# A hybrid decoder layer on one core: outer products and new states of the sample rows moved from the up-projection to behind the output projections

## The chip, the cores and the metric

The kernel runs on one core of a Trainium2 chip. The metric is the device time of one execution in microseconds; the number given is the median over runs. Engines are named as the profile does: PE is TensorE, DVE the vector engine, ACT ScalarE, POOL GpSimd, SP SyncE. SP and POOL issue the transfers that matter here (SPq and POOLq).

## The reference, cut to what matters

All arithmetic is float32. 256 prompt tokens (with 16 meta tokens in front) and 8 sample tokens go through one layer: a gated-DeltaNet branch and an RWKV-7 branch, merged by gates, an output projection, and then a product-key expert layer.

```python
# sample rows, DeltaNet branch: one step of the matrix state (8 x 4 states of 128 x 128)
S = S * jnp.exp(g)[..., None, None]
kv = jnp.einsum('bhkv,bhk->bhv', S, k)
delta = (v - kv) * beta[..., None]
S = S + k[..., :, None] * delta[..., None, :]        # the outer products and the new states
...
m = ga * (o_dn @ p['w_up_dn']) + gb * (o_rw @ p['w_up_rw'])      # up-projections
h = h + m @ p['w_out']
q = (rmsnorm(h) @ wq).reshape(T, 8, 2, 128)           # queries
s = jnp.einsum('thpc,hpnc->thpn', q, keys)            # scores
sv, si = lax.top_k(s, 16)
... candidates, top 16 of them: eidx, gates = softmax
hid = gelu(einsum('thkd,td->thk', u_tab[eidx], x))    # u rows gathered
out = einsum('thkd,thk->td', v_tab[eidx], gates * hid)  # v rows gathered
```

The new states are an output of their own (`s_dn`). Nothing later in the layer reads them; the branch's output for the sample rows is computed from the old states and `delta`.

## The kernel before, in words

**Order of the work.** Every engine has one stream written out by hand; semaphores tie them together. The line numbers are those of the kernel before. The part around the change is:

1. *Up-projection* (`pe_rest`, lines 708 to 729; DVE: lines 1037 to 1051). Sixteen steps n, eight with the RWKV weights, eight with the DeltaNet weights. In each TensorE does four matmuls of 128 x 264 into PSUM bank n % 4, and DVE multiplies by a gate (line 1041, or 1045 and the add 1047 in the second half). In steps 8 to 15 there is also `outer_product(n - 8)` on TensorE (line 702: 8 partitions x 512 columns into bank 6 or 7) and `new_states(n - 8)` on DVE (four multiply-adds of 128 x 128, line 1028). DVE lays out the right operand of the products in `spread_out(h)` (line 1020, 8 x 1024), two of them ahead and two after steps 9 and 11. SP writes the states out, one of four transfers of 512 KB each time that two products are used (`emit_sample_states`, line 535).
2. *Output projection* (`project_out`), six pieces: two for each of three tiles of tokens (128, 128, 8). DVE adds each to the residual (line 1059). After the first three come the norm of tile 0, its queries for head pair 0 and its scores, so that unit 0 can start; then the other three pieces, the norms of tiles 1 and 2, the remaining queries and scores of head pair 0, all queries and scores of head pair 1.
3. *Expert layer in 17 units.* A unit is one head of one tile of 128 tokens (units 0 to 7 tile 0, 8 to 15 tile 1; unit 16 is a half unit with the sample rows). For each: `topk(u)` on DVE writes 16 indices for each token; POOL issues 16 gathers of u rows (128 rows of 4 KB, 512 KB each) into a ring of eight buffers; DVE takes a dot product of each (`dots`, line 1146); `weights(u)` on DVE, with one tanh on ACT in its middle (`gelu`), makes the weights; TensorE multiplies the v rows, gathered into a second ring of eight, by diagonal matrices that ACT writes. A u gather waits until the dot product eight before it has freed its buffer (`u_free`), and each unit's first gather waits for its indices (`idx_ready`).

**Queues.** SP works its list in order and stops at each wait. Of the four loads of query weights (2 MB each, `wq0` to `wq3`, line 1322) wq0 is used for head pair 0, wq1 for pair 1. wq1 may go when output projection 4 is done, wq2 when the eight queries of pair 0 are done. The writes of the states stand ahead of wq0.

ACT works in order too: after the norm of tile 0 it waits for the states to be written out (`st_sent` 64), since the scores of all units (`sc_all`) lie on the memory of the states (`st`), both in region E. It then copies the queries and scores out of PSUM, and does the tanh of unit 0 (`gelu(0)`) after the third query of head pair 1.

DVE's order after the norms is half of the dots of unit 0, `topk(1)`, the other half, `weights(0)`, half of the dots of unit 1, `topk(2)`, and so on.

## Time and profile before

| | before |
|---|---|
| median of 3 runs | 1130.81 us (1130.8 to 1134.36) |
| the profiled execution | 1135.26 us |
| its span | 1133.2 us |
| PE, DVE, ACT, POOL busy | 971.0, 705.7, 262.7, 519.0 us |
| gathers (u and v), POOL | 264 + 264 of 512 KB |
| bytes moved by DMA | 334.24 MB, mean 295 GB/s |
| first gather issued | 408.90 us |

The span is the time from the first to the last instruction in the profile; the execution's own time has some 2 us around it. Busy times are shares of engines with different limits at different stages. The order of time and the waits tell which of them sets the pace where. A busy DMA share of 1 means that all sixteen DMA engines of the core are at work (it is a sum of packet times and may pass 1 a little). `bank` is PSUM, `sb_all` is all of SBUF: tiles are told apart by line and shape.

### The profile page before, as it was taken

What the parts mean: (1) busy time and instruction counts of PE and PEld (TensorE: products, weight loads), DVE (VectorE), ACT (ScalarE), POOL (GpSimd) and SP (SyncE); (2) the same over time, 40 slices, a digit from 0 to 9 for tenths busy, and PEclk for the clock granted to TensorE, in tenths of its full rate; (3) what the DMA queues carried; (4) which work ended last, traced back from release to release, by engine and by line L of the source; (5) the groups of instructions that cost most, each with busy time, mean ns of one, the idle gap of its engine ahead of it and who ended that gap; (6) DMA issues with size and microseconds to landing.
All of it is one profiled execution on the core that took longest, in us unless ns stands there. A gap on an engine that the chain in (4) does not pass through costs nothing.

```text
span 1133.2 us, 11086 instructions
## 1 busy us (share of the span) xinstructions
PE 971.0 (86%) x3667; PEld 541.1 (48%) x3667; DVE 705.7 (62%) x1868; ACT 262.7 (23%) x635; POOL 519.0 (46%) x583
## 2 busy tenths in 40 slices
PE   6999999999999999978987777777777777777787
PEld 5877688889885538634432222222222222222221
DVE  2026866972756169965676686676587577577553
ACT  2138543132340122111121111111122111111111
POOL 2000100000000036675677677777767777777763
PEclk9999989999999999989999999999999999999999
DMA  9152023553265259999999999999999999999996
GB/s 291 54 207 81 1 77 66 168 134 75 105 210 180 81 192 405 378 362 393 409 400 409 406 409 410 406 408 409 404 383 410 409 409 410 409 409 405 396 367 261
DMA packets 121638, 334.24 MB, mean 295 GB/s; under 512 B 18895, under 2 KB 36146, under 8 KB 121318
## 3 DMA queue, kind: packets, MB, share of 16 engines
q0 software_dynamic: 76032, 276.86, 62.2%
q1 hardware_dynamic: 45418, 56.63, 15.7%
q8 instruction: 30, 0.49, 0.2%
q14 instruction: 26, 0.21, 0.0%
q10 hardware_dynamic: 132, 0.04, 0.0%
HBM read 326.99 MB, written 5.74 MB: 294 GB/s over the span
## 4 chain that ended last, share of the span: by engine, by line
PE 36%; DMA 29%; DVE 18%; POOL 10%; issue 5%; ACT 1%; SPq 0%; DVEq 0%; POOLq 0%
PE bank L1426 34%; DMA sb_all<-in_peer_u,idx 21%; POOL sb_all L589 10%; DMA sb_all<-in_peer_v,idx 7%; DVE sb_all L1146 6%; DVE sb_all L1124 1%; DVE sb_all L1122 1%; DVE sb_all L1126 1%; DMA sb_all<-in_w_in 1%; ACT sb_all L1884 1%; DVE key_i L1094 1%; DVE sb_all L1087 1%; DVE key_i L1088 1%; DVE sb_all L1091 1%; DVE sb_all L1084 1%
## 5 line engine op out<-in xcount | busy, mean ns | idle before, releaser
L1426 PE MATMUL bank<-sb_all 128*128 128x512 f32 (+18 forms) x3390 | 942.1, 430 | 144.9 <-DMA sb_all<-in_peer_v,idx 136.6
L1426 PEld LDWEIGHTS bank<-sb_all 128*128 128x128 f32 (+8 forms) x3390 | 513.7, 179 | 566.8 <-DMA sb_all<-in_peer_v,idx 322.2
L1146 DVE CUSTOM_DVE_ANT_0 sb_all<-sb_all,bank 128x1024 f32<-128x1024 f32 x264 | 314.7, 1220 | 187.2 <-DMA sb_all<-in_peer_u,idx 186.9
L589 POOL DMA_INDIRECT sb_all<-in_peer_u,idx x264 | 252.4, 956 | 213.6 <-issue 159.6
L589 POOL DMA_INDIRECT sb_all<-in_peer_v,idx x264 | 252.9, 958 | 89.2 <-issue 64.1
L1884 ACT ACTIVATE sb_all<-sb_all 128x128 f32<-128x128 f32 (+9 forms) x367 | 145.0, 421 | 562.5 <-PE bank L1426 371.4
L1884 ACT ACTIVATE sb_all<-bank 128x264 f32<-128x264 f32 (+16 forms) x176 | 76.7, 454 | 291.9 <-PE bank L1426 255.6
L1416 POOL MEMSET sb_all<- 128x3456 f32 x1 | 3.0, 2987 | 126.3 <-DVE sb_all L2295 126.3
L625 POOL MEMSET sb_all<- 128x512 f32 x1 | 0.5, 524 | 117.3 <-PE bank L1426 117.3
L2174 DVE TENSOR_TENSOR sb_all<-sb_all 128x16 f32<-128x16 f32 x1 | 0.2, 177 | 64.2 <-ACT sb_all L1884 64.2
L1884 ACT ACT_TABLE_LOAD x21 | 26.9, 1283 | 7.5 <-DVE sb_all L2322 3.9
L1146 DVE DVE_READ_ACCUMULATOR2_ANT sb_all<- 128x1 f32 x264 | 21.7, 82 | 0.0
L2246 DVE SCALAR_TENSOR_TENSOR sb_all<-sb_all 128x288 f32<-128x288 f32 x36 | 16.0, 506 | 7.5 <-ACT sb_all L1884 7.5
L1418 POOL MEMSET sb_all<- 108x1024 f32 x1 | 1.0, 953 | 42.6 <-DVE sb_all L2357 42.6
L1059 DVE TENSOR_TENSOR sb_all<-sb_all,bank 128x512 f32<-128x512 f32 (+1 forms) x6 | 4.1, 683 | 25.0 <-PE bank L1426 25.0
L1124 DVE TENSOR_TENSOR sb_all<-sb_all 128x864 f32<-128x864 f32 x17 | 18.0, 1059 | 0.6
L1122 DVE TENSOR_TENSOR sb_all<-sb_all 128x864 f32<-128x864 f32 x17 | 18.0, 1059 | 0.6
L1126 DVE TENSOR_REDUCE sb_all<-sb_all 128x16 f32<-128x864 f32 x17 | 17.9, 1055 | 0.6
L1232 DVE SCALAR_TENSOR_TENSOR sb_all<-sb_all 128x1024 f32<-128x1024 f32 x8 | 10.3, 1284 | 12.7 <-DMA sb_all<-in_peer_v,idx 12.7
L1084 DVE MAX8 sb_all<-sb_all 128x8 f32<-128x128 f32 x34 | 8.2, 284 | 10.7 <-ACT sb_all L1884 10.5
L1884 ACT ACTIVATE sb_all<-bank,sb_all 96x128 f32<-96x128 f32 (+5 forms) x39 | 13.5, 422 | 4.9 <-PE bank L1426 4.9
L2406 DVE TENSOR_TENSOR sb_all<-sb_all,bank 96x256 f32<-96x256 f32 x9 | 3.8, 419 | 14.3 <-PE bank L1426 14.3
(235 smaller groups left out, 408.0 us busy)
## 6 DMA issues: line engine op xcount, KB each, us to landing
sb_all<-in_w_in SPq DMA_DIRECT2D x8, 2048.0 KB, 7.9
sb_all<-in_peer_wq SPq DMA_DIRECT2D x4, 2048.0 KB, 17.5
sb_all<-in_w_in SPq DMA_DIRECT2D x6, 1024.0 KB, 5.1
sb_all<-in_peer_u,idx POOLq DMA_INDIRECT x264, 11.0
sb_all<-in_peer_v,idx POOLq DMA_INDIRECT x264, 11.1
out<-sb_all SPq DMA_DIRECT2D x8, 512.0 KB, 4.0
sb_all<-in_w_out SPq DMA_DIRECT2D x2, 2048.0 KB, 8.5
sb_all<-in_x_prompt SPq DMA_DIRECT2D x4, 512.0 KB, 4.4
```

The source lines that it names most:

```text
L589: pool.indirect_dma_start(ring[at % 8], None, table[0], bass.IndirectOffsetOnAxis(ap=idx[:, c:c + 1], axis=0)).then_inc(landed[at % 8], 16)
L1084: k(v.max(best[:, x, 0:8], src[:, x, :]))
L1087: k(v.match_replace(curm[:, x, :], best[:, x, 0:8], src[:, x, :], NEG))
L1088: k(v.max_index(key_i[:, PT * x:PT * x + 8], best[:, x, 0:8], src[:, x, :]))
L1091: k(v.max(best[:, x, 8:16], curm[:, x, :]))
L1122: k(tt(onehot, iota.unsqueeze(1).broadcast_to([128, PT, NCAND]), row(posf, 128, PT, NCAND), ALU.is_equal))
L1124: k(tt(onehot, onehot, cidx.unsqueeze(1).broadcast_to([128, PT, NCAND]), ALU.mult))
L1126: k(v.tensor_reduce(eidf, onehot, AX, ALU.add))
L1146: v.tensor_tensor_reduce(uring[i % 8], uring[i % 8], x, 1.0, 0.0, ALU.mult, ALU.add, hdot[:, u % 2, j:j + 1]).then_inc(u_free, 1)
L1426: return nc.tensor.matmul(out, lhsT, rhs, start=start, stop=stop, **kw)
L1884: return nc.scalar.activation(out, in_, func, **kw)
L2246: step(stt(x, pre[:, f, j:j + NP], pc("conv", 12 * j + f), x, ALU.mult, ALU.add))
```

## The change

The eight outer products leave the up-projection. TensorE does products 0 and 1 behind the last output projection, the other six behind the transposes of the last two tiles and ahead of the remaining queries of head pair 0. They use banks 0 and 1 in place of 6 and 7. DVE makes the new states after the last norm: two products' worth, then two of the eight first dots of unit 0, four times over, with two spreads in between. SP writes the states out between the issue of wq0 and that of wq1. Since the states live longer, the scores of units 0 and 1 get memory of their own (`sc01`), the squares of the norm go to `xn2` in place of a scratch tile, and ACT waits for the states to be written only ahead of the second score tile (`scored(0, 1)`).

```diff
--- before.py
+++ after.py
@@ -426,12 +426,12 @@
         htok = view(T, 3, D)
         xn2 = view(C + 512, 3, D)
         xn2T = view(H, KT, NX)
-        scratch = view(I1, D)
         qT = view(G, 2, 4, NX)
         keysT = view(XN, 16, 128)
         ssc = view(I1, 2048)
         ln2row, lnfrow, xsrep = view(I2, D), view(I2 + D, D), view(I2 + 2 * D, D)
         zero512 = view(I4, 512)
+        sc01 = view(I4 + 512, 2, 256)
         sc_all = view(E, 17, 256)
         uring = [view(A + j, D) for j in (0, 1024, 2048, 6210, 7234, 3072, 4096, 5120)]
         vring = [view(W + j * D, D) for j in range(8)]
@@ -699,7 +699,7 @@
                 pe.wait_ge(spread_ready, h + 1)
                 if n >= 2:
                     pe.wait_ge(outer_used, n - 1)
-                mm(psv(6 + n % 2, 128, 4, 128), stok[0:NS, 1, 128 * h:128 * h + 128],
+                mm(psv(n % 2, 128, 4, 128), stok[0:NS, 1, 128 * h:128 * h + 128],
                    spread[h % 2][0:NS, 4 * half:4 * half + 4, :]).then_inc(outer, 1)
 
 
@@ -725,8 +725,6 @@
                 for k in range(4):
                     ins = mm(psv(n % 4, 128, NX), w[:, k, f * 128:f * 128 + 128], src[:, k, T0:NC], start=k == 0, stop=k == 3)
                 ins.then_inc(up_ready, 1)
-                if n >= 8:
-                    outer_product(n - 8)
 
             def project_out(n):
 
@@ -793,10 +791,15 @@
             scores(0, 0)
             for n in range(3, 6):
                 project_out(n)
+            pe.wait_ge(score_used, 1)
+            for n in range(2):
+                outer_product(n)
             pe.wait_ge(h_used, 4)
             turn(1, 128, 2)
             pe.wait_ge(h_used, 6)
             turn(2, NS, 4)
+            for n in range(2, 8):
+                outer_product(n)
             pe.wait_ge(xn2T_ready.sem, xn2T_ready.at(6))
             queries(0, slice(128, NX), 4, lambda q: psv(2 + q % 2, 128, NX - 128))
             scores(0, 1)
@@ -804,7 +807,7 @@
             for q in range(4):
                 query_all(1, q)
             scores_all(1)
-            pe.wait_ge(score_used, 1)
+            pe.wait_ge(outer_used, 8)
             pe.wait_ge(consts, 4)
 
             for t, (first, last) in enumerate(TILES):
@@ -848,7 +851,7 @@
             def row_root(i, n):
 
                 act.wait_ge(h_used, 2 * i + 2)
-                fn(scratch[0:n], htok[0:n, i, :], ACT.Square, accum_out=ss[0:n, i:i + 1]).then_inc(hsq, 1)
+                fn(xn2[0:n, i, :], htok[0:n, i, :], ACT.Square, accum_out=ss[0:n, i:i + 1]).then_inc(hsq, 1)
                 act.wait_ge(hsq, i + 1)
                 fn(rs[0:n, i:i + 1], ss[0:n, i:i + 1], ACT.Sqrt, scale=1.0 / D, bias=eps[0:n, 0:1]).then_inc(hroot, 1)
 
@@ -918,20 +921,20 @@
 
             row_root(0, 128)
             act.wait_ge(consts, 4)
-            act.wait_ge(st_sent, 64)
             fn(sc_all[:, 16, :], zero512[:, 0:256]).then_inc(score_free.sem, 1)
             turned(0, 128, 4)
             act.wait_ge(keys_ready.sem, keys_ready.at(4))
-            act.wait_ge(outer_used, 8)
             place_x(6, xn2[:, 0, :])
             queried(0, slice(0, 128), 0, lambda q: psv(4 * (q % 2), 128, 128))
-            scored(0, 0)
+            act.wait_ge(score, 1)
+            fn(sc01.rearrange("p u n -> p (u n)"), psv(1, 128, 512)).then_inc(score_used, 1)
             row_root(1, 128)
             row_root(2, NS)
             turned(1, 128, 2)
             turned(2, NS, 4)
             softmax_exp(0)
             queried(0, slice(128, NX), 4, lambda q: psv(2 + q % 2, 128, NX - 128))
+            act.wait_ge(st_sent, 64)
             scored(0, 1)
             scored(0, 2)
             for q in range(3):
@@ -1025,7 +1028,7 @@
                 dve.wait_ge(outer, n + 1)
                 for b in range(4):
                     m = 8 * h + 4 * half + b
-                    ins = stt(st[:, m, :], st[:, m, :], s32[0][:, m:m + 1], psv(6 + n % 2, 128, 128, at=128 * b),
+                    ins = stt(st[:, m, :], st[:, m, :], s32[0][:, m:m + 1], psv(n % 2, 128, 128, at=128 * b),
                               ALU.mult, ALU.add)
                     if b < 3:
                         step(ins)
@@ -1045,10 +1048,6 @@
                     tt(gates(f), p, gates(f), ALU.mult).then_inc(up_used, 1)
                     dve.wait_ge(up_used, n + 1)
                     tt(mm_[:, f, :], mm_[:, f, :], gates(f), ALU.add).then_inc(merged, 1)
-                if n >= 8:
-                    new_states(n - 8)
-                    if n in (9, 11):
-                        spread_out((n - 5) // 2)
 
             def residual(n):
 
@@ -1070,7 +1069,7 @@
             def topk(u):
 
                 k = Steps(dve, topk_step, u * NTOP)
-                src = sc_all[:, u, :].rearrange("p (x n) -> p x n", x=2)
+                src = (sc01 if u < 2 else sc_all)[:, u, :].rearrange("p (x n) -> p x n", x=2)
                 c, q = PT * (u % 4), u % 2
                 if u == 16:
                     dve.wait_ge(sc_sent, 16 * 16)
@@ -1206,7 +1205,12 @@
             residual(5)
             norm(1, 128)
             norm(2, NS)
-            dots(0, 0, PT // 2)
+            for n in range(8):
+                new_states(n)
+                if n in (1, 3):
+                    spread_out((n + 3) // 2)
+                if n % 2 == 1:
+                    dots(0, n - 1, n + 1)
             topk(1)
             dots(0, PT // 2, PT)
             weights(0)
@@ -1348,6 +1352,7 @@
                     emit_state_outputs(sp)
                 if name == "out1":
                     emit_norm_rows(sp)
+                if name == "wq0":
                     emit_sample_states(sp)
             emit_peer_io(sp)
```

Of SP's list, the stretch from the second output weights to the third query weights. `L535` is a write of states, `in_peer_wq` are query weights. Before:

```order
L1322 DMA sb_all<-in_w_out 128x8x512 [waits up_ready]
L539 DMA sb_all<-in_ln 128x1024 [waits branches_ready]
L540 DMA sb_all<-in_ln_f 128x1024
L535 DMA out<-sb_all 128x8x128 [waits outer_used] x4
L1322 DMA sb_all<-in_peer_wq 128x8x512 [waits up_ready]
L1322 DMA sb_all<-in_peer_wq 128x8x512 [waits h_ready]
L1322 DMA sb_all<-in_peer_wq 128x8x512 [waits query_ready] x2
```

Now:

```order
L1326 DMA sb_all<-in_w_out 128x8x512 [waits up_ready]
L539 DMA sb_all<-in_ln 128x1024 [waits branches_ready]
L540 DMA sb_all<-in_ln_f 128x1024
L1326 DMA sb_all<-in_peer_wq 128x8x512 [waits up_ready]
L535 DMA out<-sb_all 128x8x128 [waits outer_used] x4
L1326 DMA sb_all<-in_peer_wq 128x8x512 [waits h_ready]
L1326 DMA sb_all<-in_peer_wq 128x8x512 [waits query_ready] x2
```

The four writes, which wait for the new states, have moved from ahead of the first query weights to ahead of the second.

On DVE, from the norm of the last tile (8 rows) into the dots of unit 0 (`ISA` with two operands; its partner of 128x1 reads the sum out). Before:

```order
L1066 SCALAR_TENSOR_TENSOR sb_all<-sb_all 8x1024 [waits vec_step]
L1146 ISA sb_all<-sb_all,bank 128x1024 [waits u_in0,x_ready]
L1146 ISA sb_all 128x1
L1146 ISA sb_all<-sb_all,bank 128x1024 [waits u_in1]
L1146 ISA sb_all 128x1
L1146 ISA sb_all<-sb_all,bank 128x1024 [waits u_in2]
```

Now (L1031 are the new states, L1023 a spread):

```order
L1065 SCALAR_TENSOR_TENSOR sb_all<-sb_all 8x1024 [waits vec_step]
L1031 SCALAR_TENSOR_TENSOR sb_all<-sb_all,bank 128x128 [waits outer]
L1031 SCALAR_TENSOR_TENSOR sb_all<-sb_all,bank 128x128 x3
L1031 SCALAR_TENSOR_TENSOR sb_all<-sb_all,bank 128x128 [waits outer]
L1031 SCALAR_TENSOR_TENSOR sb_all<-sb_all,bank 128x128 x3
L1023 TENSOR_TENSOR sb_all<-sb_all 8x1024 [waits outer]
L1145 ISA sb_all<-sb_all,bank 128x1024 [waits u_in0,x_ready]
L1145 ISA sb_all 128x1
L1145 ISA sb_all<-sb_all,bank 128x1024 [waits u_in1]
L1145 ISA sb_all 128x1
L1031 SCALAR_TENSOR_TENSOR sb_all<-sb_all,bank 128x128 [waits outer]
```

Ahead of each pair of dots there are now two groups of new states, and ahead of the first two pairs a spread as well.

On TensorE, from the last output projection to the second query of the last two tiles (L744 are transposes of the normed tiles). Now:

```order
L1431 MATMUL bank<-sb_all 8x512 [waits w_landed0]
L1431 MATMUL bank<-sb_all 8x512 x7
L1431 MATMUL bank<-sb_all 128x512 [waits spread_ready,score_used]
L1431 MATMUL bank<-sb_all 128x512 [waits spread_ready]
L744 MATMUL bank<-sb_all 128x128 [waits xn2_ready,h_used]
L744 MATMUL bank<-sb_all 128x128 x7
L744 MATMUL bank<-sb_all 128x8 [waits xn2_ready,h_used]
L744 MATMUL bank<-sb_all 128x8 x7
L1431 MATMUL bank<-sb_all 128x512 [waits outer_used,spread_ready] x6
L1431 MATMUL bank<-sb_all 128x136 [waits query_used,w_landed2,xn2T_ready]
L1431 MATMUL bank<-sb_all 128x136 x7
L1431 MATMUL bank<-sb_all 128x136 [waits query_used,w_landed2]
```

Before, the same rows without the ones of 128x512; the six in one row stand between the transposes and the queries, and wait for the new states on DVE.

## Rows read from the trace of the kernel before

**Rows 1.** Busy time of each engine between 600 and 800 us: stretch, us, engines (instructions), granted clock, DMA share, GB/s.

```profile
600.00:800.00 200.00, 153.05 (x310) 52.33 (x309) 140.10 (x399) 32.37 (x92) 147.33 (x154) 1.00 1.02 408
```

**Rows 2.** The chain of waits near its end: start us, us, what.

```profile
1111.66 7.58 DMA sb_all<-in_peer_v,idx
```

**Rows 3.** DVE in order of time, up-projection: start us, us, line, operation, count, [idle before].

```profile
339.06 0.43 DVE L1041 TENSOR_TENSOR sb_all<-bank,sb_all 128x264 f32<-128x264 f32 x1 [1.11 <-PE bank L1426]
340.84 0.43 DVE L1041 TENSOR_TENSOR sb_all<-bank,sb_all 128x264 f32<-128x264 f32 x1 [1.35 <-PE bank L1426]
342.62 0.43 DVE L1045 TENSOR_TENSOR sb_all<-bank,sb_all 128x264 f32<-128x264 f32 x1 [1.35 <-PE bank L1426]
...
346.71 1.12 DVE L1028 SCALAR_TENSOR_TENSOR sb_all<-sb_all,bank 128x128 f32<-128x128 f32 x4
347.75 1.21 DVE L1020 TENSOR_TENSOR sb_all<-sb_all 8x1024 f32<-8x1024 f32 x1
348.88 0.41 DVE L1045 TENSOR_TENSOR sb_all<-bank,sb_all 128x264 f32<-128x264 f32 x1
...
363.84 0.43 DVE L1045 TENSOR_TENSOR sb_all<-bank,sb_all 128x264 f32<-128x264 f32 x1 [0.85 <-PE bank L1426]
```

**Rows 4.** The same view, first two residuals, last residual, and the first dot.

```profile
372.09 0.69 DVE L1059 TENSOR_TENSOR sb_all<-sb_all,bank 128x512 f32<-128x512 f32 x1 [6.07 <-PE bank L1426]
378.86 0.69 DVE L1059 TENSOR_TENSOR sb_all<-sb_all,bank 128x512 f32<-128x512 f32 x1 [6.08 <-PE bank L1426]
...
416.98 0.68 DVE L1059 TENSOR_TENSOR sb_all<-sb_all,bank 8x512 f32<-8x512 f32 x1 [6.19 <-PE bank L1426]
...
420.58 1.20 DVE L1146 CUSTOM_DVE_ANT_0 sb_all<-sb_all,bank 128x1024 f32<-128x1024 f32 x1
```

**Rows 5.** POOL in order of time: gather 0, first gather of unit 1, of unit 2.

```profile
408.90 1.13 POOL L589 DMA_INDIRECT sb_all<-in_peer_u,idx  x1 [99.14 <-issue]
...
440.46 0.94 POOL L589 DMA_INDIRECT sb_all<-in_peer_u,idx  x1 [3.53 <-DVE sb_all L1146]
...
472.08 0.94 POOL L589 DMA_INDIRECT sb_all<-in_peer_u,idx  x1 [4.67 <-DVE sb_all L1146]
```

**Rows 6.** Busy time by stretch, as in rows 1.

```profile
354.00:358.00 4.00, 4.00 (x15) 2.27 (x14) 3.11 (x8) 0.00 (x0) 0.00 (x0) 1.00 0.40 131
412.00:472.00 60.00, 54.50 (x252) 39.29 (x251) 51.42 (x147) 14.29 (x37) 36.30 (x38) 0.94 1.03 405
421.00:426.50 5.50, 5.21 (x27) 5.12 (x27) 5.50 (x11) 2.65 (x7) 3.99 (x5) 0.50 1.03 402
472.00:474.00 2.00, 2.00 (x9) 1.51 (x8) 2.00 (x5) 0.00 (x0) 1.62 (x2) 1.00 0.89 315
```

**Rows 7.** Landing times of query weights issued at 366.5, 410.1 and 432.0 us.

```profile
DMA to landing us min/median/max: 8.9/8.9/8.9
...
DMA to landing us min/median/max: 15.3/15.3/15.3
...
DMA to landing us min/median/max: 19.7/19.7/19.7
```

**Rows 8.** ScalarE in order of time: third query of pair 1, tanh, fourth query.

```profile
445.42 0.39 ACT L1884 ACTIVATE sb_all<-bank 128x264 f32<-128x264 f32 x1 [3.19 <-PE bank L1426]
448.37 0.22 ACT L1884 ACTIVATE sb_all<-sb_all 128x16 f32<-128x16 f32 x1 [2.57 <-DVE sb_all L1161]
449.00 0.39 ACT L1884 ACTIVATE sb_all<-bank 128x264 f32<-128x264 f32 x1 [0.41 <-PE bank L1426]
```

**Rows 9.** DVE in order of time: top-k 1, weights 0, first dot, top-k 2.

```profile
429.71 0.47 DVE L1084 MAX8 sb_all<-sb_all 128x8 f32<-128x128 f32 x2
...
449.05 0.24 DVE L1174 TENSOR_SCALAR sb_all<-sb_all 128x16 f32<-128x16 f32 x1
450.94 1.22 DVE L1146 CUSTOM_DVE_ANT_0 sb_all<-sb_all,bank 128x1024 f32<-128x1024 f32 x1 [1.66 <-DMA sb_all<-in_peer_u,idx]
...
461.27 0.48 DVE L1084 MAX8 sb_all<-sb_all 128x8 f32<-128x128 f32 x2
```

## The prediction

> **What bounds the kernel now.** I read the long windows first. Between 600 and 800 us the DMA engines are at a busy share of 1.02 and move 408 GB/s while the vector engine (DVE) is busy 140 of 200 us and TensorE 153 [rows 1]: the gathered expert rows set the pace. That stretch holds 154 gathers, so one gather of 512 KB takes 200 / 154 = 1.30 us of all sixteen DMA engines. The chain of waits ends in the last v gather, issued at 1111.66 us, 7.58 us before its rows are used [rows 2]. So from the moment the DMA engines saturate, the end of the run is (work left for the DMA engines) plus (time in which they lie idle). Earlier, until the first gather is issued at 408.90 us, the path is TensorE: up-projection, output projection, norm, queries, scores, top-k of unit 0 [rows 4, 5].
>
> **What the change takes off the path before the gathers.** In the second half of the up-projection one step takes 3.03 us: its eight multiplies by the gates run from 342.62 to 363.84 us, seven intervals in 21.22 us. In the first half, without an outer product, two successive steps lie 340.84 − 339.06 = 1.78 us apart [rows 3]. DVE work of a step after the change (0.43 + 0.43 us) fits into 1.78 us, so TensorE stays the bound. Seven intervals shrink by 1.25 us: −8.75 us. The last outer product used to lie between the last step and the first output projection; now TensorE waits there for the multiply and the add (0.43 us each) and the way back. Before: 363.84 us to the first residual's start at 372.09 us [rows 3, 4] is 8.25 us, of which 6.77 us (the distance to the next residual, 378.86 us) is the projection. After: about 0.95 + 6.8 = 7.8 us: −0.45 us more. All that follows, to the first gather, keeps its length: **−9.2 us**. The first gather goes to 399.7 us; the last residual, 416.98 us, to 407.8 us; the end of the third norm, 420.58 us [rows 4], to 411.4 us. The weights of that stretch come early enough: the first query weights take 8.9 us [rows 7], are asked for when the up-projection ends (357.3 us) and wanted near 378 us.
>
> **What it adds to DVE behind the norms.** Eight groups of four multiply-adds; one group occupies DVE from 346.71 to 347.75 us, 1.04 us net [rows 3]: 8.3 us. Two spreads of 8x1024, 347.75 to 348.88 us, 1.13 us each: 2.3 us. Together 10.6 us. They cost nothing in their old place, where DVE waited for TensorE anyway. In the new place DVE waits for nothing (the chain runs straight through its dots from 420.58 to 429.71 us [rows 4, 9]). TensorE can give each outer product in time: its only wait is that new states n−2 are done. So the first eight dots end at 429.71 − 9.2 + 10.6 = 431.1 us, 1.4 us later than before, and the indices of unit 1 come 1.4 us later: the gather that went out at 440.46 us [rows 5] goes at 441.9 us. The head start of 9.2 us is spent by DVE alone.
>
> **What this does to the DMA engines.** Gather 8 and the following ones need ring buffers that dots set free. After: gathers 0 to 7 as early as 399.7 us, then two per pair of dots: a pair comes every 2·1.04 + 1.13 + 2.28 = 5.5 us, with 2.6 us of gather in it. By 431.2 us fourteen gathers are out, 14·1.30 = 18.2 us, with three state writes. Before, these engines were saturated all through 412 to 472 us (share 1.03 [rows 6]). The state writes used to run beside the projections, where the engines were a third to half busy; now they compete. Between 354 and 358 us one of them is all that moves, at a share of 0.40 for 4.0 us, so one is 1.6 us of all engines [rows 6]; four are 6.5 us. Idle time after: 401.7 to 431.2 us is 29.5 us, less 18.2 and 3·1.6: 6.4 us. Balance so far: −9.2 + 6.5 + 6.4 = **+3.7 us**. The state rows are 512 bytes long. By the Trainium skill, page "DMA: Bandwidth & Descriptors", section "Specifications", transfers from 512 bytes up run at line rate; four writes would then be 4·512 KB at 408 GB/s, 5.1 us, and the sum 1.4 us less. The trace here shows 1.6 us for one, not 1.3, and it decides.
>
> **The new wait.** SyncE's queue is in order. The four state writes now stand between the issue of query weights wq0 and wq1 and wait for the new states. The last state is done one pair of dots before 431.1 us, at 428.8 us, so wq1, issued before at 410.1 us, goes out at 429.3 us. How long it takes is not in the trace for that moment. Bounds: 8.9 us (wq0, engines nearly free) and 19.7 us (wq2, issued at 432.0 us amid gathers); wq1 itself took 15.3 us beside starting gathers [rows 7], which is the nearest state. I take 15.3 plus 1.6 us for the state write ahead of it: it lands at 446.2 us. By the same page of the Trainium skill, section "Queues, rings and completion order", each engine alternates between its queues packet by packet, so 2 MB beside gathers take twice their own time. By that rule alone, 5.1 us become 10.3 us and wq1 lands some 3 us earlier than I take it; the rows show 15.3 us, latency included.
>
> Behind wq1 wait: TensorE's four queries of head pair 1, 3.58 us apart (445.42 to 449.00 us [rows 8]); it will have stood idle for some ten microseconds and then starts at the lower clock level, 1.2 GHz: before the change it waited for the norms up to 419 us, and then the granted clock was 0.50 from 421 to 426.5 us [rows 6], which costs half of 5.5 us, 2.7 us. ScalarE reads three of these queries before it does the tanh of unit 0 (448.37 us [rows 8]). New time of that tanh: 446.2 + 3·3.58 + 2.7 + 0.5 = 460.2 us. DVE has its input ready at 448.37 + 1.4 = 449.8 us and stands still until then, with the dots of unit 1 and the top-k of unit 2 behind it. The dots that ran 450.94 to 461.27 us [rows 9] run from 461.1 (460.2 + 0.9, as before from the tanh to the end of the weights, 449.29 us) to 470.2 us at DVE's own pace (9.1 us): +9.0 us. The top-k after them keeps its length; the gather at 472.08 us, the first with the indices of unit 2 [rows 5], goes at 481.1 us. In both kernels forty gathers and wq1 and wq2 are then through and the DMA engines nearly empty (before: share 0.89 at 472 to 474 us [rows 6]), so this shift is final. The balance agrees: +3.7, then about 2.5 us idle while gather 24 waits for the first dot of unit 1, and about 3 us idle before 483 us against 1 before: +8.2 us. TensorE's work on unit 0 starts 11 to 12 us later; the ring of v rows gives it about as much room, and the engines have a deep backlog there, so I cost that at nothing; if the backlog goes, it adds up to 3 us.
>
> **Sum: +9.0 us.** The profiled execution took 1135.26 us, the median of the runs is 1130.81 us; I add to the median: 1139.8 us.
>
> **Rivals.**
> 1. *wq1 lands early* (as wq0, 8.9 us). Then tanh is at 452, DVE hardly waits, and what stays is the balance, +2.6 to +3.7 us: 1134 us. For it: at 431 us the gathers queue is short. Against: six gathers are issued in the same 8 us. Chance 0.20.
> 2. *The head start survives* (other side). The mechanism: state writes fall wholly into holes of the DMA engines while DVE's dots are fed from the early gathers, and the later waits are absorbed by slack I do not see. Where nothing is left but the earlier start and the writes it is −9.2 + 6.5 = −2.7 us, 1128 us; if even the writes are hidden, 1121.6 us. It decides if the engines lie idle under 2.7 us between 401 us and saturation; I count 6.4 us in a stretch whose order is fixed by ring waits. For it: just after 472 us the engines move only 315 GB/s [rows 6], and that hole may close when the arrivals shift. Chance 0.10, of which 0.03 within 0.3%.
> 3. *More waits*: wq1 takes 19.7 us and wq2, queued right behind it, makes TensorE late for unit 0 as well, or the up-projection's step doesn't shrink: +13.4 to +16 us, 1145 us. Chance 0.12.
> 4. The forecast, +9 us: chance 0.58.
>
> **How the numbers follow.** A measurement of this kernel can tell about 0.3%, 3.4 us. Faster: 0.07 (rival 2). Same: 0.03 of rival 2, and 0.11 of rival 1, whose time lies on the bound. Slower: the rest, 0.79. The range reaches from rival 1 with the writes at line rate (+1.7 us, 1132.5) to wq1 at 19.7 us with a little of the TensorE delay (1146); it leaves out the faster cases and the end of rival 3.
>
> **What would show it.** After: gate multiplies 1.78 us apart to the last; the first gather at 399.7 us; DMA share clearly under 1 between 402 and 431 us; state writes at about 414, 419, 425 and 429 us; wq1 issued near 429 us and landing near 446 us; DVE idle for some 10 us inside the weights of unit 0, released by ScalarE; the first gather of unit 2 near 481 us, and a constant shift from there on. I am wrong if wq1 lands before 440 us, if DVE does not stand still near 450 us, or if the shift at 481 us is made up later.

## The result, and the profile after

The changed kernel takes 1146.47 us (median of 4 runs, 1145.72 to 1148.33) against 1131.66 us for the kernel before on the same chip: a ratio of 1.0121, 95% interval 1.0103 to 1.0139. The forecast was 1139.8 us in a range of 1132.5 to 1146.0, and slower with a chance of 0.79. The direction and the chain of causes came out; the size was 14.8 us and not 9.0, and the time half a microsecond beyond the range. The forecast was laid on the median of three runs, 1130.81 us; a fourth run moved the median before to 1131.66 us. On the first base the ratio gives 1144.5 us, inside the range.

The span of the profiled execution grew from 1133.2 to 1146.6 us. Executions also differ ahead of the changed place: the two spreads that stay in the up-projection start at 335.26 us before and at 336.91 us after, over all runs of this study between 333.3 and 339.1 us, with nothing changed ahead of them. So profiles are compared below from the first gather on.

The up-projection and the first output projection, on the vector engine (DVE) in order of time, after. Columns as in [rows 3]:

```profile
342.50 0.43 DVE L1044 TENSOR_TENSOR sb_all<-bank,sb_all 128x264 f32<-128x264 f32 x1 [1.35 <-PE bank L1431]
344.28 0.43 DVE L1048 TENSOR_TENSOR sb_all<-bank,sb_all 128x264 f32<-128x264 f32 x1 [1.35 <-PE bank L1431]
...
356.75 0.43 DVE L1048 TENSOR_TENSOR sb_all<-bank,sb_all 128x264 f32<-128x264 f32 x1 [0.88 <-PE bank L1431]
...
365.00 0.69 DVE L1058 TENSOR_TENSOR sb_all<-sb_all,bank 128x512 f32<-128x512 f32 x1 [7.34 <-PE bank L1431]
```

The gate multiplies stand 1.78 us apart to the last (356.75 − 344.28 = 12.47 us for seven intervals), against 3.03 us in [rows 3]. The first residual comes 8.25 us behind the last multiply (365.00 − 356.75), as long as before [rows 3, 4]: the small extra 0.45 us of the prediction did not appear.

POOL in order of time, after; [rows 5] has the same three events:

```profile
401.99 1.13 POOL L589 DMA_INDIRECT sb_all<-in_peer_u,idx  x1 [92.01 <-issue]
...
418.17 0.93 POOL L589 DMA_INDIRECT sb_all<-in_peer_u,idx  x1 [3.79 <-DVE sb_all L1145]
...
423.65 0.94 POOL L589 DMA_INDIRECT sb_all<-in_peer_u,idx  x1 [3.31 <-DVE sb_all L1145]
...
428.00 0.94 POOL L589 DMA_INDIRECT sb_all<-in_peer_u,idx  x1 [2.17 <-DVE sb_all L1145]
...
432.35 0.94 POOL L589 DMA_INDIRECT sb_all<-in_peer_u,idx  x1 [2.18 <-DVE sb_all L1145]
...
444.20 0.94 POOL L589 DMA_INDIRECT sb_all<-in_peer_u,idx  x1 [4.69 <-DVE sb_all L1145]
...
468.18 0.94 POOL L589 DMA_INDIRECT sb_all<-in_peer_u,idx  x1 [14.35 <-DVE sb_all L1145]
...
486.53 0.93 POOL L589 DMA_INDIRECT sb_all<-in_peer_u,idx  x1 [3.48 <-DVE sb_all L1145]
```

Gather 0 goes 6.9 us earlier, 8.6 us when the later start of this execution (1.65 us) is taken off. From the ninth on, the gathers come in pairs each behind a pair of dots, with 2.2 to 3.8 us of waiting between. Then unit 1 starts 3.7 us later than in [rows 5], 2.1 us with the 1.65 us off. The wait of 14.35 us at 468.18 us is new, and unit 2 starts at 486.53 us, 14.45 us later.

The query weights after (issue time in the first line of each pair, below it the time to landing), against [rows 7]:

```profile
L1326 SPq DMA_DIRECT2D sb_all<-in_peer_wq x1: 582/582/582, 431.4 to 431.4; - x1
DMA to landing us min/median/max: 20.9/20.9/20.9
...
L1326 SPq DMA_DIRECT2D sb_all<-in_peer_wq x1: 379/379/379, 438.9 to 438.9; - x1
DMA to landing us min/median/max: 27.6/27.6/27.6
```

wq1 goes out at 431.4 us and lands 20.9 us later; wq2 takes 27.6 us behind it. ScalarE (ACT) and DVE in order of time show who waits:

```profile
441.37 0.59 ACT L1889 ACTIVATE sb_all<-bank 8x512 f32<-8x512 f32 x1 [0.32 <-PE bank L1431]
458.44 0.39 ACT L1889 ACTIVATE sb_all<-bank 128x264 f32<-128x264 f32 x1 [16.48 <-PE bank L1431]
...
465.60 0.39 ACT L1889 ACTIVATE sb_all<-bank 128x264 f32<-128x264 f32 x1 [3.19 <-PE bank L1431]
465.88 0.21 ACT L1889 ACTIVATE sb_all<-sb_all 128x16 f32<-128x16 f32 x1
```
```profile
451.90 0.18 DVE L1160 TENSOR_TENSOR sb_all<-sb_all 128x16 f32<-128x16 f32 x1
...
466.12 0.18 DVE L1164 SCALAR_TENSOR_TENSOR sb_all<-sb_all 128x16 f32<-128x16 f32 x1 [13.98 <-ACT sb_all L1889]
...
466.69 1.22 DVE L1145 CUSTOM_DVE_ANT_0 sb_all<-sb_all,bank 128x1024 f32<-128x1024 f32 x1
```

The first query of pair 1 comes 16.5 us behind the last score tile, the tanh of unit 0 directly behind the third query at 465.88 us, as against 448.37 us in [rows 8], and DVE stands still for 13.98 us in the weights of unit 0. The DMA engines meanwhile (columns as in rows 1):

```profile
420.00:430.00 10.00, 8.04 (x11) 2.91 (x11) 10.00 (x27) 0.00 (x0) 3.91 (x5) 0.50 0.91 280
430.00:440.00 10.00, 9.63 (x70) 9.42 (x70) 9.69 (x48) 1.14 (x4) 5.80 (x7) 0.85 1.05 366
450.00:460.00 10.00, 7.67 (x24) 6.19 (x25) 2.04 (x8) 0.39 (x1) 2.92 (x4) 0.66 1.03 401
460.00:470.00 10.00, 9.52 (x44) 7.78 (x43) 3.81 (x8) 1.28 (x4) 1.51 (x2) 1.00 0.48 178
470.00:480.00 10.00, 8.65 (x43) 5.85 (x43) 9.83 (x42) 3.83 (x11) 7.56 (x9) 1.00 0.89 317
```

At 460 to 470 us the DMA share is 0.48, where before it was 1.03 all through 412 to 472 us [rows 6]. That is some five microseconds of the DMA engines, which bound the run from there on, gone in one hole.

### The profile page after: what moved, and what is told of

It reads as the page before. It is cut to its first block, busy times and chain, and to the rows that moved or that the text cites. A ratio compares the mean times of both kernels' runs of the same rounds, so it can differ in the third digit from the quotient of the medians.

```text
span 1146.6 us, 11089 instructions
## 1 busy us (share of the span) xinstructions
PE 975.7 (85%) x3667; PEld 547.2 (48%) x3667; DVE 705.2 (62%) x1868; ACT 262.8 (23%) x635; POOL 519.7 (45%) x583
## 4 chain that ended last, share of the span: by engine, by line
PE 41%; DMA 31%; DVE 12%; POOL 10%; issue 5%; ACT 1%; SPq 0%; DVEq 0%; POOLq 0%
PE bank L1431 39%; DMA sb_all<-in_peer_u,idx 17%; DMA sb_all<-in_peer_v,idx 10%; POOL sb_all L589 10%; DMA sb_all<-in_peer_wq 4%; DVE sb_all L1145 3%; ACT sb_all L1889 1%; DMA sb_all<-in_w_in 1%; DVE sb_all L1123 1%; DVE sb_all L1121 1%; DVE sb_all L1125 1%; DVE sb_all L1031 1%; DVE key_i L1093 0%; DVE sb_all L1086 0%; DVE key_i L1087 0%
## 5 line engine op out<-in xcount | busy, mean ns | idle before, releaser
L1431 PEld LDWEIGHTS bank<-sb_all 128*128 128x128 f32 (+9 forms) x3390 | 519.5, 181 | 576.2 <-DMA sb_all<-in_peer_v,idx 303.1
L1083 DVE MAX8 sb_all<-sb_all 128x8 f32<-128x128 f32 x34 | 8.2, 283 | 10.5 <-ACT sb_all L1889 10.5
L1164 DVE SCALAR_TENSOR_TENSOR sb_all<-sb_all 128x16 f32<-128x16 f32 (+1 forms) x17 | 3.0, 177 | 18.8 <-ACT sb_all L1889 18.8
## 6 DMA issues: line engine op xcount, KB each, us to landing
sb_all<-in_peer_wq SPq DMA_DIRECT2D x4, 2048.0 KB, 20.9
```

The lines of the kernel that those rows point to most:

```text
L1083: k(v.max(best[:, x, 0:8], src[:, x, :]))
L1431: return nc.tensor.matmul(out, lhsT, rhs, start=start, stop=stop, **kw)
```

## The experiments

All of them were compared with the kernel before on their own chip (1134.2 to 1134.7 us there). In the table "unit 2" is the time from gather 0 to the first gather of unit 2, and "rest" the time from gather 0 to the end of the span, both from the profiles (POOL's rows in order of time). Where gather 0 comes 8.6 us earlier, a rest that is 8.6 us longer means no gain. The repeat of e6 has 70.8 and 729.8 us where e6 has 71.4 and 731.8, so differences of 2 us in the last column mean nothing.

| kernel | ratio to before (95%) | gather 0, from the first spread | unit 2 | rest |
|---|---|---|---|---|
| before | 1 | 73.6 | 63.2 | 724.3 |
| changed | 1.0121 (1.0103 to 1.0139) | 65.1 | 84.5 | 744.6 |
| e1 wq1 ahead of the writes | 1.0008 (0.9996 to 1.0021) | 64.9 | 71.4 | 730.9 |
| e2 before, wq1 late | 1.0105 (1.0082 to 1.0128) | 73.9 | 73.4 | 734.9 |
| e3 before, no products | 0.9937 (0.9915 to 0.9958) | 65.2 | 63.2 | 723.7 |
| e4 changed, tanh first | 1.0074 (1.0052 to 1.0096) | 64.9 | 79.5 | 739.7 |
| e5 e1, top-k 1 early | 1.0007 (0.9990 to 1.0024) | 64.9 | 72.3 | 733.1 |
| e6 e5, dots and tanh first | 0.9982 (0.9970 to 0.9993) | 65.0 | 71.4 | 731.8 |
| e7 before, top-k 1 early | 1.0001 (0.9985 to 1.0018) | 74.0 | 63.2 | 722.6 |
| e8 e1, small writes | 1.0012 (1.0000 to 1.0024) | 64.9 | 71.8 | 730.7 |
| e9 e1, no new states | 0.9987 (0.9976 to 0.9999) | 65.0 | 68.4 | 729.8 |
| e10 e6, top-k 1 back | 1.0003 (0.9988 to 1.0018) | 65.0 | 71.8 | 729.9 |
| e11 e9 with e8 | 0.9982 (0.9967 to 0.9997) | 65.0 | 67.9 | 729.2 |

**e1 and e2: the wait in SyncE's queue, taken away and put in.** e1 is the changed kernel with

```diff
-                if name == "wq0":
+                if name == "wq1":
                     emit_sample_states(sp)
```

> The changed kernel with one line moved: SyncE issues the query weights wq1 ahead of the four state writes instead of behind them. Theory A (the wait in SyncE's queue is the main cost): wq1 goes out near 404 us and lands before 422 us, the queries of head pair 1 start when those of pair 0 end (about 441 us) and not at 452 us, the tanh of unit 0 comes at its input (about 452 us, not 466), the first gather of unit 2 comes 3 to 5 us later than before (475 to 477 us, not 486.5). Whole: 1135 to 1137 us, that is +3 to +5 us on the kernel before, which is the DMA balance of the prediction (+3.7). Theory B (the new states ahead of the first dots and the competing state writes are the main cost, the order of the queue only moves the waiting): 1142 us or more.

e2 is the kernel before with a wait ahead of the issue of wq1:

```diff
                     sp.wait_ge(*freed[before])
+                    if name == "wq1":
+                        sp.wait_ge(u_free, 7)
```

> The kernel before with nothing but one added wait: SyncE issues wq1 only when seven dots of unit 0 are done, near 428 us instead of 410 us. Theory A: it lands at 445 to 450 us, the tanh of unit 0 comes at 460 to 465 us instead of 448, and the run is 8 to 13 us longer: 1140 to 1145 us. Theory B: the DMA engines are full from 412 us on and the bytes are the same, so others' gathers go first and little is lost: 1131 to 1135 us.

Both went by theory A in the main point. e1 is level with the kernel before; wq1 goes out at 401.8 us and takes 15.0 us, and the hole at 460 to 470 us is gone. It is better than theory A had it: the first gather of unit 2 goes at 472.06 us and not at 475 to 477.

```profile
L1326 SPq DMA_DIRECT2D sb_all<-in_peer_wq x1: 378/378/378, 401.8 to 401.8; - x1
DMA to landing us min/median/max: 15.0/15.0/15.0
```
```profile
451.63 0.18 DVE L1164 SCALAR_TENSOR_TENSOR sb_all<-sb_all 128x16 f32<-128x16 f32 x1 [0.70 <-ACT sb_all L1889]
```
```profile
420.00:430.00 10.00, 8.26 (x16) 3.62 (x15) 10.00 (x26) 0.00 (x0) 3.74 (x4) 0.50 1.01 330
430.00:440.00 10.00, 9.63 (x74) 9.03 (x73) 9.65 (x45) 1.73 (x5) 5.62 (x6) 0.91 1.04 358
460.00:470.00 10.00, 10.00 (x32) 5.88 (x31) 9.62 (x46) 1.79 (x6) 6.74 (x7) 1.00 1.03 408
```

DVE waits 0.70 us there for the tanh, not 13.98. In e2 the bytes, the products and the states are those of before, and the run is 1.05% longer, 11.9 us:

```profile
464.94 0.93 POOL L589 DMA_INDIRECT sb_all<-in_peer_u,idx  x1 [14.11 <-DVE sb_all L1146]
...
483.30 0.93 POOL L589 DMA_INDIRECT sb_all<-in_peer_u,idx  x1 [3.48 <-DVE sb_all L1146]
```
```profile
430.00:460.00 30.00, 16.02 (x78) 13.18 (x77) 18.66 (x64) 2.53 (x6) 13.39 (x14) 0.72 1.03 398
460.00:480.00 20.00, 18.17 (x81) 12.77 (x80) 16.74 (x59) 5.68 (x17) 11.52 (x12) 1.00 0.80 293
```

The same POOL wait of 14.1 us and the same drop of the DMA share (0.80 over 460 to 480 us). So a late wq1 costs about 12 us by itself (e2: 1.05%), and the place of four writes in the in-order queue, which makes it late, some 13 us (the changed kernel against e1: 1.13%), nearly all that the change lost. e1 did not show the +3.7 us of the prediction's balance, though: it came out at +1.

**e4: is the tanh the only link?** The changed kernel, on ScalarE:

```diff
-            for q in range(3):
-                queried_all(1, q)
             gelu(0)
-            queried_all(1, 3)
+            for q in range(4):
+                queried_all(1, q)
```

> The changed kernel with ScalarE's tanh of unit 0 ahead of its reads of the queries of head pair 1 instead of behind the third. wq1 stays late. Theory A, with the tanh as the link to the vector engine: the weights of unit 0 are ready near 453 us, dots of unit 1 end near 463 us, but the top-k of unit 2 still needs the scores of pair 1 (near 472 us), so the first gather of unit 2 gains only 3 to 5 us (482 to 484 us); gathers 24 to 31 go out some 14 us earlier and fill the hole of the DMA engines at 460 to 470 us. Whole: 1140 to 1143 us. If the tanh were the only link: 1135 to 1137 us. If the stall of the vector engine costs nothing: 1146 us, as the changed kernel.

1142.36 us, as theory A had it. Unit 2 comes 5.1 us earlier, since gathers 24 to 31 no longer wait for DVE, and what remains is the top-k of unit 2, which needs the scores of pair 1. The order of reads on ScalarE is worth 5 us when the weights are late, out of about 13.

**e3: what the head start is worth.** The kernel before without

```diff
-                if n >= 8:
-                    outer_product(n - 8)
...
-                if n >= 8:
-                    new_states(n - 8)
-                    if n in (9, 11):
-                        spread_out((n - 5) // 2)
```

The new states are left out, and two of the four spreads with them; the writes carry the old ones and wait for the gate multiplies instead of the new states.

> The kernel before with the eight outer products and the new states left out (two of the four spreads too); the state writes stay where they are and carry the old states. It shows what a start of the gathers 8.7 us earlier is worth when nothing is added behind. If the start of the gathers sets the end (both theories' first step, -8.7 to -9.2 us): 1122 to 1123 us, with the first gather of unit 2 near 463 us. If the stretch up to unit 2 has slack of its own, the gain is 5 us or less: 1126 us or more.

0.9937, 7.1 us less (4.8 to 9.6 by the interval), with gather 0 8.5 us earlier and everything behind it the same length (63.2, 723.7 us). The first step of the prediction holds: by the profile, a microsecond at the start of the gathers is a microsecond at the end, if nothing is put behind them.

So e1 has the head start of 8.6 us and loses 8.2 us somewhere between gather 0 and unit 2 (71.4 against 63.2 us). The next runs look for it.

**e8: the state writes.** e1 with

```diff
-                sp.dma_start(s_dn[0, :, h].rearrange("b k v -> k b v"), st[:, 8 * h:8 * h + 8, :])
+                sp.dma_start(s_dn[0, 0:1, h].rearrange("b k v -> k b v"), st[:, 8 * h:8 * h + 1, :])
```

so that seven eighths of the new states are not written.

> e1 with seven eighths of the state writes left out (only the states of the first sample row are written; the waits stay). If the moved writes cost what their engines' time says, 1.6 us each: 5 to 6 us less than e1. If they fall into holes of the DMA engines at 414 to 432 us: 0 to 2 us less.

No gain (1.0012 against 1.0008, each within 0.0013), and not the 5 to 6 us of full-price writes. The engines' share shows why:

```profile
420.00:430.00 10.00, 8.24 (x11) 3.10 (x12) 10.00 (x27) 0.00 (x0) 3.88 (x5) 0.50 0.74 230
430.00:440.00 10.00, 9.63 (x71) 9.37 (x69) 9.69 (x47) 1.13 (x4) 5.63 (x6) 0.86 0.88 272
460.00:470.00 10.00, 9.52 (x30) 5.79 (x31) 9.59 (x46) 2.77 (x10) 7.79 (x8) 1.00 1.03 408
```

Where e1 has 1.01 and 1.04 at 420 to 440 us, e8 has 0.74 and 0.88: without the writes the engines just lie idle, since the gathers come in pairs behind the dots. The difference of the two is 4.3 us of engine time for 1.86 MB, 3.5 writes, that is 1.2 us a write. The 1.6 us that I had taken was too much. The Trainium skill, page "DMA: Bandwidth & Descriptors", section "Specifications", has transfers from 512 bytes up at line rate; the estimate of 1.3 us made by that rule was nearer to these rows.

**e5, e6, e7, e10: the vector engine's order.** e5 is e1 with `topk(1)` moved to between `residual(3)` and `residual(4)`, where DVE waits for TensorE; e7 the same in the kernel before.

> e1 (the change with wq1 ahead of the state writes) with the top-k of unit 1 moved into the time in which the vector engine waits for the last two output projections. Theory A (what ends last before saturation is the supply of gathers, and the vector engine's 10.6 us of new work cut it): the gather at 443 us goes out without a wait near 439 us, the first gather of unit 2 comes 5 to 8 us earlier if the scores of head pair 1 are there in time, and the DMA engines lose 2 to 3 us less before 480 us: 2 to 3 us less than e1, 1 to 2 us less than the kernel before. Theory B (in e1 the DMA engines have no hole left): as e1.

> The kernel before with only the top-k of unit 1 moved early, as in e5. The vector engine's chain to unit 2 gets 8.7 us shorter. If the DMA engines are what bounds from 412 us on (share 1.03): 0 to -2 us, since only the start and the bytes count. If the vector engine's chain to unit 2 bounds: -6 to -9 us.

Both as if nothing had been done. In e7 unit 1 starts 3.8 us earlier after gather 0 (27.7 us, 31.6 before), and unit 2 at the same 63.2 us. DVE gives the time back waiting for gathered rows, 4.94 us in one place: the DMA engines bound, as read from [rows 6]. In e5 the time that was taken off DVE's chain came back as a wait in the same place:

```profile
452.77 0.18 DVE L1164 SCALAR_TENSOR_TENSOR sb_all<-sb_all 128x16 f32<-128x16 f32 x1 [10.61 <-ACT sb_all L1889]
```

10.61 us, for the tanh, which waits for the third query of pair 1 on TensorE. e6 adds to e5

```diff
             for n in range(8):
+                if n % 2 == 0:
+                    dots(0, n, n + 2)
                 new_states(n)
                 if n in (1, 3):
                     spread_out((n + 3) // 2)
-                if n % 2 == 1:
-                    dots(0, n - 1, n + 1)
```

and the order of e4 on ScalarE; e10 is e6 with `topk(1)` back behind the dots.

> e5 with each pair of dots of unit 0 ahead of its two new states, and with the tanh of unit 0 ahead of the reads of the queries of pair 1. The first ring buffers come free 3.2 us earlier and the tanh hangs on nothing late. Theory A: 1 to 3 us less than e5. Theory B: as e1 and e5; the head start is then used up by the state writes alone.

> e6 with the top-k of unit 1 back in its old place: wq1 ahead of the writes, dots ahead of new states, tanh ahead of the queries of pair 1. e5 showed nothing gained from the early top-k. If the gain of e6 came from the earlier ring buffers: as e6, 0.1 to 0.3% under the kernel before. If it needed the early top-k too: as e1, within 0.1% of before.

> e6 again, in more rounds: whether it is under the kernel before (0.1 to 0.3%) or the same.

e6 came out at 0.9982 and, repeated, at 0.9989 (0.9973 to 1.0005); e10 at 1.0003. e6 is the best version found here that computes everything, 1 to 2 us under the kernel before and some 15 us under the changed one by the ratios, but the second measurement doesn't tell it from no change, nor from e10. In both kernels the tanh, though ahead of the pair-1 queries, still stands behind ScalarE's wait for the state writes to land: ScalarE is idle for 5.43 us there in e6 and for 2.25 us in e10.

**e9 and e11: the multiply-adds on DVE, and both together.** e9 is e1 with the four multiply-adds of a product replaced by one on a single column, so that the new states are left out but products, spreads and waits stay. e11 has e8's writes as well.

> e1 with the new states left out on the vector engine (one element of a column in place of four 128x128 multiply-adds; products, spreads, waits and state writes stay). e8 showed that the writes cost nothing there. Theory A (the 8.3 us of multiply-adds between the first dots are what uses up the head start): 5 to 8 us less than e1 and than the kernel before, near e3's 7.4 us. Theory C (the products on TensorE, the lower clock and the moved writes use it up): within 2 us of e1.

> e9 and e8 together: wq1 ahead, new states left out on the vector engine, and seven eighths of the state writes left out; products, spreads and waits stay. e8 (writes gone) and e9 (new states gone) each gained 2 us or less. Theory D (either alone fills the gap: without the new states the DMA engines are full and the writes cost their 6.5 us, without the writes the starved ring leaves the engines idle in their place): 6 to 8 us less than the kernel before, as e3. Theory C (the outer products on TensorE, at the lower clock, hold the tanh of unit 0 and with it the ring): within 1 us of e9, 1 to 3 us less than before.

e9 gained 2.4 us on e1, e11 2.9 us, by the ratios. That is well short of the 5 to 8 us of theory A and the 6 to 8 us of theory D: leaving out the writes and the multiply-adds, alone or together, doesn't give the head start back. It doesn't follow that DVE's work costs nothing in e1. There, and in e10, it is the chain itself:

```profile
431.95 0.47 DVE L1083 MAX8 sb_all<-sb_all 128x8 f32<-128x128 f32 x2
```
```profile
454.22 0.18 DVE L1163 SCALAR_TENSOR_TENSOR sb_all<-sb_all 128x16 f32<-128x16 f32 x1 [0.21 <-ACT sb_all L1888]
```

The first row is the start of top-k 1 in e1, 31.3 us after gather 0, against 20.8 us before (429.71 − 408.90 [rows 5, 9]): 10.5 us more, as forecast. From the first new state to the first gather of unit 2 DVE in e1 waits only once, the 0.70 us for the tanh. The second row is the same place in e10, where the tanh doesn't stand behind the pair-1 queries: 0.21 us, as in the kernel before, and unit 2 comes at 71.8 us all the same. Of the 10.5 us some 2 are paid by waits for gathered rows that the kernel before had (1.66 us in [rows 9]); the rest is the 8.2 us.

When DVE's work goes, a second chain of nearly the same length shows. The weights of unit 0 in e9, then ScalarE in e9, then the weights in e11:

```profile
448.34 0.18 DVE L1160 SCALAR_TENSOR_TENSOR sb_all<-sb_all 128x16 f32<-128x16 f32 x1 [3.68 <-ACT sb_all L1885]
```
```profile
442.48 1.60 ACT L1885 ACTIVATE sb_all<-bank 128x512 f32<-128x512 f32 x4 [9.27 <-DMA out<-sb_all]
```
```profile
450.33 0.18 DVE L1160 SCALAR_TENSOR_TENSOR sb_all<-sb_all 128x16 f32<-128x16 f32 x1 [1.98 <-ACT sb_all L1885]
```

DVE in e9 reaches these weights 6.1 us earlier after gather 0 than in e1, and loses half of it there, waiting 3.68 us for the tanh; ScalarE, ahead of the tanh, has waited 9.27 us for the state writes to land. e11 with its small writes hasn't this second wait, and DVE still waits 1.98 us for the tanh. What is left in e11 and not in e3 are the eight products on TensorE, the two later spreads (2.3 us) and the waits between them. TensorE in e11, in order of time, and ScalarE:

```profile
413.08 2.59 PE L744 MATMUL bank<-sb_all 128*128 128x128 f32 x16 [0.34 <-DVE sb_all L1061]
415.53 7.17 PE L1427 MATMUL bank<-sb_all 8*128 8x512 f32 x8
423.21 13.11 PE L1427 MATMUL bank<-sb_all 8*128 8x512 f32 x68 [0.52 <-DVE sb_all L1030]
436.70 16.65 PE L1427 MATMUL bank<-sb_all 128*128 128x128 f32 x80 [0.37 <-ACT sb_all L1885]
```
```profile
449.81 0.39 ACT L1885 ACTIVATE sb_all<-bank 128x264 f32<-128x264 f32 x1 [3.19 <-PE bank L1427]
450.09 0.21 ACT L1885 ACTIVATE sb_all<-sb_all 128x16 f32<-128x16 f32 x1
```

The same in e3:

```profile
410.44 2.60 PE L744 MATMUL bank<-sb_all 128*128 128x128 f32 x16 [2.25 <-DVE sb_all L1059]
413.33 9.79 PE L1419 MATMUL bank<-sb_all 128*128 128x136 f32 x64 [0.29 <-ACT sb_all L1877]
423.49 16.65 PE L1419 MATMUL bank<-sb_all 128*128 128x128 f32 x80 [0.37 <-ACT sb_all L1877]
```
```profile
439.63 0.22 ACT L1877 ACTIVATE sb_all<-sb_all 128x16 f32<-128x16 f32 x1 [2.64 <-DVE sb_all L1154]
```

The first row of each is the transposes of the last tiles; the last one begins with the scores of pair 0 and holds the pair-1 queries. Between them e3 has the queries of the last two tiles alone, and gets to the last row 13.1 us after the transposes; in e11 products stand in front of these queries (two matmuls each, so four of them in the 7.17 us of the second row), and the last row comes 23.6 us after the transposes. The tanh comes 47.2 us after gather 0 in e11 (450.09 − 402.87), 39.2 us in e3 (439.63 − 400.40): 8.0 us later. In e3 it comes when its input is ready (idle 2.64 us, released by DVE); in e11 it comes behind the third query, and DVE waits. That wait of 1.98 us is only part of the 8.0. DVE itself reaches the weights 6.2 us later after gather 0 in e11 than in e3: by the two spreads, by the one-column operations, and by 0.99 and 1.40 us of waiting for products.

So the moved work has lengthened two chains, DVE's and the one through TensorE and ScalarE to the tanh, and in e1 they end within 0.7 us of each other; each run that shortens one runs into the other. How much of the second is due to the products, and how much to the spreads and the writes, is argued from these rows: a kernel with the spreads and without the products was not run.

## Why the prediction was right, and where its size was off

- *The start.* −9.2 us forecast, −8.6 measured in the profile (73.6 to 65.1 us from the first spread); e3 shows it carries through to the end. The 0.45 us for the last step was not there: TensorE waits 1.04 us for the gates, starts the projection at 357.76 us and gives the first residual at 365.00 us, 7.24 us later and not 6.8; with the wait it comes to the same 8.25 us.
- *DVE's added work.* 10.6 us forecast; from the first new state at 413.48 us to the end of the eighth dot at 433.15 us it is 19.7 us, against 9.13 us before: 10.5 us. Unit 1 later by 1.4 us forecast, 2.1 measured.
- *The new wait.* wq1's issue at 429.3 us forecast, 431.4 measured, 429.7 with the 1.65 us off. Its landing was the term that was mis-sized: 16.9 us forecast (15.3 of [rows 7] and 1.6 for the write ahead), 20.9 measured, over the upper bound of 19.7 us that I had from wq2. It met more than I had counted: besides the last write, gathers of unit 0's end and of v rows issued at 432 to 439 us, and from 444 us those of unit 1. e2 gives the same picture without the moved writes: wq1, issued at 429.5 us, lands after 19.2 us, and wq2, issued 3.1 us behind it, after 30.5 us. So the nearest row was wq2's 19.7 us, amid gathers, and not wq1's 15.3 us. The write ahead may account for the 1.7 us between e2's 19.2 us and the 20.9 us; that is a comparison of two kernels, not a test of it. The rule of alternating queues in the Trainium skill, page "DMA: Bandwidth & Descriptors", section "Queues, rings and completion order", gave some 3 us less than my value, and so was further off here.
- *The chain behind it.* Tanh at 460.2 us forecast, 465.88 measured: 4.0 us from the landing, 1.65 us from the run. Unit 2 +9.0 forecast, +12.8 measured (14.45 less 1.65). From there on the shift stays: rest 744.6 − 724.3 − 8.6 = +11.7 us.
- *The rest of the difference.* The medians differ by 14.8 us, the two profiled executions by 13.1; I have no cause for the difference of the two; the spread from run to run ahead of the changed place is of that size.
- *The balance.* +3.7 us was forecast for the case that wq1 comes early. e1, which is that case, shows +1 us. Writes were over-priced, and idle engines and writes were added as if they could not overlap; e8 shows that they do. That e1 still gains nothing is what the prediction said at first, "the head start of 9.2 us is spent by DVE alone": e1 and e10 bear it out. What the prediction priced at nothing is the second chain behind it, the outer products ahead of the remaining queries and the wait for the writes ahead of the tanh. "TensorE can give each outer product in time" holds for DVE in e1; in e9 and e11, where DVE is faster, it doesn't, and there the second chain takes half of what DVE gives back. The lower bound of the range was not worked out either: +3.7 less the 1.4 of line-rate writes is +2.3 us, not +1.7.
- *Rivals.* Rival 1 (wq1 early) is e1 and did not occur by itself. Rival 2 needed engines that are full from 402 us; share 0.91 and 280 GB/s at 420 to 430 us speak against it. Rival 3 was the nearest in number (+13.4 to +16 us, chance 0.12), and half right: wq1 took 19.7 us and more, but wq2, landing at 466.5 us, held up nobody; TensorE's only wait for query weights between 450 and 520 us is the 11.00 us for wq1.

## What to carry to other kernels

Work that is moved off the path takes its waits along: look at what is queued behind the moved step in each in-order queue, the DMA-issuing one first, and put loads that others need ahead of writes that nobody is waiting for yet. Here one line of order in that queue was worth 12 to 13 us, more than the whole aim of the move. And count the moved work on every chain that it now stands in. Here it took 8.7 us off TensorE in one place and put 10.5 us on DVE, and a second chain, through TensorE and ScalarE to a tanh, became as long. With two chains that end within 0.7 us of each other, taking the work off one shows only a small gain (3 us at unit 2 in e9), and that is no proof that the work was free.

## What the runs showed of the hardware

- A 2 MB load that lands in 8.9 us alone took 15.0 to 15.3 us beside the first gathers, 19.2 to 19.7 us amid steady gathers, 20.9 us with a write ahead of it, and 27.6 to 30.5 us when another load of 2 MB stood before it in the same queue (kernel before, changed kernel, e1 and e2).
- The granted clock of TensorE was 0.50 (1.2 GHz) all through 420 to 430 us of the changed kernel, where it stops for 1.74 us between pairs of products, waiting for DVE (below; x4 is the four matmuls of two products, in 3.75 us; the second row is the last pair and the queries behind it). In the old place, 342 to 366 us before, it had no stops and the clock was 1.00. I had counted on the lower level only for the queries behind the wait.

```profile
420.22 3.75 PE L1431 MATMUL bank<-sb_all 8*128 8x512 f32 x4 [1.74 <-DVE sb_all L1031]
425.70 13.12 PE L1431 MATMUL bank<-sb_all 8*128 8x512 f32 x68 [1.74 <-DVE sb_all L1031]
```

- Executions whose instructions are the same up to there reach the first spread at 333.3 to 339.1 us, while the time from the first gather to unit 2 repeats much better: 63.2 us in the kernel before, e3 and e7, and 71.4 and 70.8 us in e6 and its repeat.
